# The last down block by token halves, with the norm vector multiplied in beside the products

## The edit

The last of the four blocks is done by token halves: all four units for tile 0 first, then all four again for tile 1. The norm vector `mlp_post` is multiplied into the first two column quarters of `acc_y` while products run, into the third and fourth inside `last_rows`. Each tile then gets its own sum, root and reciprocal, and one fused pass per column quarter multiplies by the row factor and adds `x`. A store goes out for each quarter of each tile.

```diff
@@ -476,7 +476,7 @@
             c.n["unit"] += 1
         c.n["block"] += 1
 
-    def halves_mm(pe, c, kts, hi, lo, n):
+    def halves_mm(pe, c, kts, hi, lo, n=None, k0=0):
 
         u0, b0, per = c.n["unit"], c.n["block"], kts // 2
         for m in range(TT):
...
@@ -486,11 +486,11 @@
                     if k == 0:
                         pe.wait_ge(acc_free[b % 2], c.freed(b - 2))
                     pe.wait_ge(lo_ready, u0 + i + 1)
-                elif i == 3:
+                elif i == 3 and n is not None:
                     half_turn(pe, c, n, 0, 0)
                 for j in range(2):
                     wh, wl = (w[:, s, j * BLK:(j + 1) * BLK] for w in (w_hi, w_lo))
-                    ah, al = (a[:, k + j, m * P:(m + 1) * P] for a in (hi, lo))
+                    ah, al = (a[:, k0 + k + j, m * P:(m + 1) * P] for a in (hi, lo))
                     o = psum[:, 2 * (b % 2) + m, :]
                     nc.tensor.matmul(o, ah, wh, start=(k + j == 0), stop=False)
                     nc.tensor.matmul(o, ah, wl, start=False, stop=False)
...
@@ -1131,11 +1132,10 @@
             c.stage(None)
         if upto >= 6:
             hidden(2)
-        for q in range(4):
-
-            sp.wait_ge(ready("x_quarter"), 8 + q + 1)
-            col = slice(q * BLK, (q + 1) * BLK)
-            for m in range(TT):
+        for m in range(TT):
+            for q in range(4):
+                sp.wait_ge(ready("x_out"), 4 * m + q + 1)
+                col = slice(q * BLK, (q + 1) * BLK)
                 sp.dma_start(out[0, m * P:(m + 1) * P, col], x[:, m, col]).then_inc(ready("stored"), 16)
         sp.wait_ge(ready("stored"), 16 * TT * 4)
 
...
@@ -1292,10 +1292,14 @@
                 last = A_(away[:, m, col], src[:, m, col], ACT.Square, accum_out=sumsq[:, 4 * m + q:4 * m + q + 1])
             last.then_inc(ready("squared"), 1)
 
-        def row_rms(k):
-
-            act.wait_ge(ready("square_sum"), k)
-            root(rms[:, 0:2], rms[:, 2:4], eps6, 1 / D).then_inc(ready("row_rms"), 1)
+        def last_rows():
+
+            for m in range(TT):
+                act.wait_ge(ready("last_added"), m + 1)
+                A_(dump[:, m, 3 * BLK:], acc_y[:, m, 3 * BLK:], ACT.Square,
+                   accum_out=sumsq[:, 4 * m + 3:4 * m + 4]).then_inc(ready("row_squared"), 1)
+                act.wait_ge(ready("square_sum"), m + 1)
+                root(rms[:, m:m + 1], rms[:, 2 + m:3 + m], eps6, 1 / D).then_inc(ready("row_rms"), 1)
 
         def ssm_first(u):
 
...
@@ -1800,8 +1804,8 @@
             c.stage(beside)
             blocks_only(4, kts)
             c.stage(None)
-            for j in (2, 3):
-                squares_of_out(first + j, j)
+            squares_of_out(first + 2, 2)
+            last_rows()
 
         def squares_of_out(b, j):
 
...
@@ -1840,7 +1844,6 @@
             root(mlp_rs, mlp_rs, eps6, 1 / D).then_inc(ready("mlp_root"), 1)
             act.wait_ge(ready("mlp_scale"), 1)
             hidden(2)
-            row_rms(1)
 
 
     @block.vector
...
@@ -2012,24 +2015,38 @@
                            op0=ALU.mult, op1=ALU.add)
             last.then_inc(ready("x_quarter"), 1)
 
-        def row_rms(k):
-
-            dve.wait_ge(ready("squared"), 4 * k)
-            V.reduce_sum(rms[:, 2:4], sumsq.rearrange("p (m q) -> p m q", q=4), AX_X).then_inc(ready("square_sum"), 1)
-            dve.wait_ge(ready("row_rms"), k)
-            link(V.reciprocal(rms[:, 0:2], rms[:, 0:2]))
-
-        def add_normed(k, g, g_ready):
-
-            row_rms(k)
-            dve.wait_ge(ready(g_ready), 16)
-            for q in range(4):
-                col = slice(q * BLK, (q + 1) * BLK)
-                for m in range(TT):
-                    last = STT(out=acc_y[:, m, col], in0=acc_y[:, m, col], scalar=rms[:, m:m + 1], in1=g[:, col],
-                               op0=ALU.mult, op1=ALU.mult)
-                link(last)
-                TENS(x[:, :, col], x[:, :, col], acc_y[:, :, col], ALU.add).then_inc(ready("x_quarter"), 1)
+        def out_gained(j):
+
+            if j == 0:
+                dve.wait_ge(ready("mlp_post_g"), 16)
+            dve.wait_ge(ready("squared"), j + 1)
+            col = slice(j * BLK, (j + 1) * BLK)
+            for m in range(TT):
+                TENS(acc_y[:, m, col], acc_y[:, m, col], mlp_post[:, col], ALU.mult)
+
+        def last_rows(b):
+
+            c.n["half"] += 1
+            for m in range(TT):
+                if m == 0:
+                    dve.wait_ge(half_done, c.n["half"])
+                else:
+                    dve.wait_ge(w_used, c.until(c.n["unit"]))
+                q = slice(3 * BLK, 4 * BLK)
+                TENS(acc_y[:, m, q], acc_y[:, m, q], psum[:, 2 * (b % 2) + m, :], ALU.add).then_inc(ready("last_added"), 1)
+                dve.wait_ge(ready("last_added"), m + 1)
+                TENS(last_gained[:, m, :], acc_y[:, m, q], mlp_post[:, q], ALU.mult)
+                if m == 0:
+                    out_gained(2)
+                dve.wait_ge(ready("row_squared"), m + 1)
+                V.reduce_sum(rms[:, 2 + m:3 + m], sumsq[:, 4 * m:4 * m + 4], AX_X).then_inc(ready("square_sum"), 1)
+                dve.wait_ge(ready("row_rms"), m + 1)
+                link(V.reciprocal(rms[:, m:m + 1], rms[:, m:m + 1]))
+                for j in range(4):
+                    col = slice(j * BLK, (j + 1) * BLK)
+                    of = last_gained[:, m, :] if j == 3 else acc_y[:, m, col]
+                    STT(out=x[:, m, col], in0=of, scalar=rms[:, m:m + 1], in1=x[:, m, col], op0=ALU.mult,
+                        op1=ALU.add).then_inc(ready("x_out"), 1)
 
         pr = lambda k: par[:, k, :]
         def done(name):
...
@@ -2576,6 +2593,9 @@
                 out_ = add_out(end, b, dst, j)
                 return (out_, stats_at(b, j)) if which < 2 else (out_,)
             outs = outs_beside(kts, out_of, before)
+            if which == 2:
+                outs[3:4] = [(7, lambda: out_gained(0)), outs[3], (11, lambda: out_gained(1))]
+                outs.pop()
             for j in range(4):
                 block_split(unit_lo, dve, c, kts, BLK)
             if which == 1:
...
@@ -2586,6 +2606,7 @@
                 return
             for _, out_ in outs:
                 out_()
+            last_rows(c.n["block"] - 1)
 
 
         lead_early(unit_lo, dve, c)
...
@@ -2615,7 +2636,6 @@
             dve.wait_ge(ready("mlp_root"), 1)
             V.reciprocal(mlp_rs, mlp_rs).then_inc(ready("mlp_scale"), 1)
             hidden(2)
-            add_normed(1, mlp_post, "mlp_post_g")
 
 
     @block.tensor
...
@@ -3011,10 +3031,10 @@
             if which == 1:
                 c.stage(second_pe)
                 c.base += 24
-            for _ in range(2 if which == 0 else 4):
+            for _ in range((2, 4, 3)[which]):
                 block_mm(pe, c, kts, BLK, *last_hidden(which))
-            if which == 0:
-                halves_mm(pe, c, kts, *last_hidden(which), 2)
+            if which != 1:
+                halves_mm(pe, c, kts, *last_hidden(which), 2 if which == 0 else None)
 
         def of_x(m, k):
             return x[:, m, k * P:(k + 1) * P]
```

More of the change, by code:

```diff
@@ L824, in build @@
     acc_y = big(4096, [P, TT, D])
+    last_gained = big(0, [P, TT, BLK])
     HELD = 4
```

## The program it belongs to

```python
def rmsnorm(x, g):
    xf = x.astype(jnp.float32)
    y = xf * lax.rsqrt(jnp.mean(xf * xf, axis=-1, keepdims=True) + EPS)
    return (y * g.astype(jnp.float32)).astype(x.dtype)
...
        h = rmsnorm(x, norm_mlp_pre[l])
        f = jnp.square(jax.nn.relu(h @ w_ff1[l])) @ w_ff2[l]
        x = x + rmsnorm(f, norm_mlp_post[l])
    return x
```

## The kernel as it stood

| what | value |
|---|---|
| time, median of 3 runs | 3489.09 us (3487.42 to 3489.4) |
| profiled execution, its own time | 3487.58 us |
| its span in the profile | 3485.4 us |
| TensorE busy | 3437.1 us, 99% of the span |
| VectorE busy | 1945.3 us, 56% |
| ScalarE busy | 1618.8 us, 46% |
| mean granted TensorE clock | 0.996 |
| chain that ended last, by engine | PE 96%, DVE 3%, ACT 1% |

### Profiler output for the unedited kernel

How to read it: one execution, slowest core, us unless ns; L and a number is a source line. 1 busy time by engine, 2 the same in 40 slices (tenths; PEclk the granted TensorE clock), 3 DMA queues, 4 the chain that set the end, 5 groups by cost and what they waited for, 6 DMA issues and landing times.

```text
span 3485.4 us, 42675 instructions
## 1 busy us (share of the span) xinstructions
PE 3437.1 (99%) x15818; PEld 2802.3 (80%) x15818; DVE 1945.3 (56%) x2306; ACT 1618.8 (46%) x2071; POOL 300.9 (9%) x414
## 2 busy tenths in 40 slices
PE   8999999999999999999999999999999999999997
PEld 7788878888888888777878878888888788888886
DVE  4544475455555755666575544567544745555555
ACT  4544444444444455454444444346556644444443
POOL 0000010000000000002490003000370000000000
PEclk9999999999999999999999999999999999999999
DMA  7556566556656455456556547665654566556653
GB/s 233 170 165 179 193 202 193 187 181 199 190 177 201 155 176 157 127 193 170 183 177 201 188 156 226 188 199 156 195 169 150 160 188 188 184 188 193 191 186 117
DMA packets 333508, 630.09 MB, mean 181 GB/s; under 512 B 33229, under 2 KB 35505, under 8 KB 331841
## 3 DMA queue, kind: packets, MB, share of 16 engines
q1 hardware_dynamic: 327152, 605.30, 55.8%
q0 software_dynamic: 6224, 23.02, 2.1%
HBM read 624.86 MB, written 2.33 MB: 180 GB/s over the span
## 4 chain that ended last, share of the span: by engine, by line
PE 96%; DVE 3%; ACT 1%; issue 0%; DMA 0%; SPq 0%; DVEq 0%; ACTq 0%
PE psum L258 29%; PE psum L260 28%; PE psum L259 28%; PE psum L312 3%; PE psum L875 1%; DVE weights_lo L220 1%; PE psum L555 1%; PE psum L888 0%; PE psum L472 0%; PE psum L473 0%; PE psum L474 0%; PE psum L557 0%; PE psum L556 0%; PE psum L2925 0%; PE psum L2945 0%; DVE x L1930 0%
## 5 line engine op out<-in xcount | busy, mean ns | idle before, releaser
L220 DVE TENSOR_TENSOR weights_lo<-weights_raw,weights_hi 128x1024 fp32r<-128x1024 f32 x1143 | 1408.0, 1245 | 1180.4 <-ACT weights_hi L213 1179.7
L213 ACT CAST weights_hi<-weights_raw 128x1024 fp32r<-128x1024 f32 x1143 | 1197.6, 1050 | 1674.3 <-PE psum L260 1660.3
L258 PE MATMUL psum<-weights_hi,act_hi 128*128 128x512 f32 x3080 | 1224.1, 397 | 0.6 <-DVE weights_lo L220 0.5
L260 PE MATMUL psum<-weights_hi,act_lo 128*128 128x512 f32 x3080 | 1202.3, 390 | 0.0
L259 PE MATMUL psum<-weights_lo,act_hi 128*128 128x512 f32 x3080 | 1200.6, 390 | 0.0
L258 PEld LDWEIGHTS psum<-weights_hi,act_hi 128*128 128x128 f32 x3080 | 579.0, 188 | 123.8 <-issue 8.6
L260 PEld LDWEIGHTS psum<-weights_hi,act_lo 128*128 128x128 f32 x3080 | 578.4, 188 | 123.8
L259 PEld LDWEIGHTS psum<-weights_lo,act_hi 128*128 128x128 f32 x3080 | 579.5, 188 | 114.1
L258 PE MATMUL psum<-weights_hi,hid_hi 128*128 128x512 f32 x1320 | 524.3, 397 | 2.5 <-DVE weights_lo L220 1.3
L260 PE MATMUL psum<-weights_hi,hid_lo 128*128 128x512 f32 x1320 | 514.5, 390 | 0.0
L259 PE MATMUL psum<-weights_lo,hid_hi 128*128 128x512 f32 x1320 | 514.3, 390 | 0.0
(11 more groups left out here) (431 smaller groups left out, 1888.4 us busy)
## 6 DMA issues: line engine op xcount, KB each, us to landing
weights_raw<-in_ffn_wgu SPq DMA_DIRECT2D x344, 512.0 KB, 4.3
weights_raw<-in_w_ff SPq DMA_DIRECT2D x256, 512.0 KB, 3.9
weights_raw<-in_ffn_wd SPq DMA_DIRECT2D x176, 512.0 KB, 3.8
weights_raw<-in_even_w_in SPq DMA_DIRECT2D x120, 512.0 KB, 3.6
weights_raw<-in_w_in SPq DMA_DIRECT2D x64, 512.0 KB, 3.7
weights_raw<-in_odd_w_in SPq DMA_DIRECT2D x60, 512.0 KB, 3.7
weights_raw<-in_odd_w_o SPq DMA_DIRECT2D x32, 512.0 KB, 3.9
weights_raw<-in_w_out SPq DMA_DIRECT2D x32, 512.0 KB, 3.8
```

The source lines that it names most:

```text
L213: nc.scalar.copy(w_hi[:, u % SPLIT_SLOTS, :size], raw[:, u % RAW_SLOTS, :size]).then_inc(hi_ready, 1)
L220: nc.vector.tensor_tensor(w_lo[:, u % SPLIT_SLOTS, :size], raw[:, u % RAW_SLOTS, :size], w_hi[:, u % SPLIT_SLOTS, :size].bitcast(F32), ALU ...
L258: nc.tensor.matmul(o, ah, wh, start=(k + j == 0), stop=False)
L260: last = nc.tensor.matmul(o, al, wh, start=False, stop=(k + j == kts - 1))
```

## Measured

The kernel needs nearly the same time, 0.3% less.

Over eight runs each, the kernel before takes 3488.35 us and the changed one 3478.26 us, 10.1 us or 0.29% less; ratio 0.997, 95% interval 0.9962 to 0.9979. The time lies 0.04 us under the range of the prediction. A second set of runs gave 3489.22 and 3479.27 us, 9.95 us less, ratio 0.9972, interval 0.9961 to 0.9982.

The account below looks back on a forecast made before the run. The prediction took TensorE to bound the kernel almost to the end, with VectorE's serial tail setting the end. VectorE's 8.3 us and perhaps 0.4 for stores entered as 8.6: 3489.1 - 8.6 = 3480.5 us, range 3478.3 to 3482.6.

Parts of the forecast that it names:

- the forecast of the direction: Whole kernel, a gain of 0.2% being 7.0 us: faster 0.8, same 0.17, slower 0.03.
- TensorE does not stall: Last block: first half needs the fourth unit at 3460.75, its low part split by 3459.06, so TensorE should not wait.
- the way to a slower kernel that was named: Last block: TensorE waits, its clock falls to the lower level, 10.9 us double, giving 3491.4 us; slower had chance 0.03.
- VectorE's terms: VectorE's tail: 6.1 us for the first half to 3468.2, 0.7 late for the second, then 4.9 to 3473.1.
- The saving of 8.3: End of VectorE's last pass: 3473.1 against 3481.40 in the kernel before, 8.3 us less.
- the end behind the last pass: After VectorE's last pass: one store instead of two there, perhaps 0.4 us more gained.
- the start of the sum: Time of the kernel before, from which the predicted gain was taken: 3489.1 us.
- the 8.6: Total gain taken from 3489.1 us, covering VectorE's earlier end (8.3) and the shorter store end (perhaps 0.4).
- Stores by token half: Behind the last pass: one store instead of two, though four stores now come 0.7 us apart.

## Looking back

### Why the forecast of the direction was right and its size too small

**The main cause.** The change takes 10.1 us off because VectorE's serial work behind the last products ends 8.44 us sooner, measured from the middle of the last block (19.29 us before, 10.85 after), and the end behind its last pass is 1.34 us shorter (4.00 to 2.66 us). Two undone parts show what the 8.44 hang on. With the last block done whole again, the kernel took 3482.69 us and kept 4.6 of the 10.1 us; VectorE did the same work 5.4 us later, counted from the start of the block. With the norm vector multiplied in behind the row factor again, in two passes a quarter instead of the fused one, it took 3482.29 us and kept 5.0; VectorE's tail was 15.72 us instead of 10.82. The two losses add up to more than 8.44, since each tile for itself costs more than both together: those 15.72 us for one tile after the other compare with 13.83 us (3467.57 to 3481.40) in the kernel before, which runs one add of 128x1024 in 1.22 us for two of 0.69, and forms one factor for both tiles. 5.44 + 4.90 less these 1.89 is 8.45.

**Right: TensorE does not stall.** The prediction had the first half need the block's fourth unit 3 x 1.36 us into the block, with its low part ready before. The low part ended at 3459.64, and it was needed at 3457.24 + 4.08 = 3461.32. Both halves ran at a granted clock of 1.00, so the way to a slower kernel that was named, TensorE waiting in the last block and falling to the lower clock level, did not come.

**Right: VectorE's terms.** VectorE's work behind the first half's products was put at 6.1 us (the listed terms add up to 6.0) and measured 5.98. It was put 0.7 us late for the second half and was 0.58 late; the work behind that half was put at 4.9 us and measured 4.84. The saving of 8.3 came out as 8.44. The Trainium skill, "VectorE: DVE Perf Modes", section "The TRN2 errata — SBUF-src ops pay a fixed extra latency per instruction", gives (N+151)/0.96 ns for an add of two float32 tensors; for 512 that is 691 ns, and single passes of that size have 0.69 us in the trace of the changed kernel.

**The step that failed: the end behind the last pass.** The prediction priced one store less behind the last pass at "perhaps 0.4 us more", a size that was not worked out from a row; the end became 1.34 us shorter. Some 0.5 of it is the pair: with the last two stores released together in the changed kernel, the end took 3.17 us instead of 2.66. The other 0.8 were no property of the stores. In the kernel before, an instruction packet was moved between 3483.0 and 3483.5 while the last store was on its way, and six packets of the stores came 0.3 to 0.8 us behind the rest. With 24 small clears added to VectorE's stream of that kernel, well ahead of the end, the packet moved to before 3460 and the end took 3.20 us, close to the 3.17 us of the pair in the changed kernel; each of these ends is read from one profile. The changed kernel has a different VectorE stream, and its packet falls in the last block, at 3459.5, away from the stores. So, by the profiles, some 0.8 us of the gain come from when a packet of instructions happens to be loaded. By time alone that kernel with the clears is not told from the one before (ratio 0.9989 to 1.0007).

The Trainium skill, "DMA: Bandwidth & Descriptors", section "Queues, rings and completion order", says that each DMA engine takes turns between the queue rows it has work for, a whole packet at a time, and that row 14 of the queues serves refill among others. The trace agrees that the instruction packet is on queue 14, and the profile without it beside the stores has no stragglers. The Trainium skill, "DMA: Bandwidth & Descriptors", section "Anatomy of one DMA — SWDGE (gpsimd) path", fits a transfer that GpSimd issues as 2.0 us plus its bytes at 436 GB/s; as an estimate that makes 2.6 us for 256 KB. Here SyncE issues the stores, and the median of them landed 2.2 us after its issue in the changed kernel; from the end of the last pass to the end of the span, the four profiles with one store behind the last pass show 2.54 to 2.66 us.

**The range.** The forecast of 3480.5 us lies 2.24 us over the measured 3478.26. Of that 0.75 is the start of the sum, 3489.1 from three runs where eight runs give 3488.35; 1.18 are the terms, 9.78 by the traces against 8.6: 0.94 the end behind the last pass, 0.14 VectorE's saving, and 0.1 that the 8.6 lay below the 8.3 and 0.4 it was added from. The last 0.3, between 9.78 in the traces and 10.09 in the medians, stays unsettled; single runs of one kernel spread over 2 us and more, and the interval of the ratio, 7.3 to 13.3 us less, holds the 8.6 as well as the 9.78. So the sizes rest on the profiles.

**Stores by token half.** The prediction counted them only for the last store. With the stores put back to quarters of both tiles, the kernel took 3480.48 us: 2 MB then leave at 380 GB/s behind the last passes, and the end takes 5.35 us. It is no part of the gain, since the kernel before had room between its pairs; it is what the faster passes would have run into.

### What to carry to other kernels

Where the program ends in a serial tail of one engine, halving the last block by independent rows lets half of that tail run under the other half's products; count the tail from the middle of the block, multiply in the row-independent factors while the engine still waits, and set the price of separate passes (1.9 us here) against it. Once passes are shorter than their stores take (0.69 us a pass against 1.4 us for 512 KB here), release the stores as soon as their rows are done, or the end moves to the DMA queue. Read the last microseconds packet by packet before you price them: a straggling end can belong to something else than the stores.

### What the runs showed of the hardware

A load of instructions can delay a kernel's own transfer: one packet (47 of them carry 0.38 MB in the profile of the kernel before, some 8 KB each) went with 0.8 us more behind the last pass. It moved when only VectorE's instructions were changed, in the kernel before with 24 clears and in the changed kernel with the norm vector multiplied in behind the row factor, where it came between 3470 and 3475, in the gap between the stores of the two tiles; that it is VectorE's stream is inferred from that. The trace does not tell which of the 16 DMA engines moved a packet. That the last five stragglers come 0.08 us apart, one after another, fits one engine that was held up while the others went on.
